# Down projection of the routed experts: fp32 matmuls replaced by three fp32r products, with the weights split two blocks ahead

## The chip, the cores and the metric

The kernel runs on one core of a Trainium2 chip. The metric is the device time of one execution in microseconds. Three runs of the kernel before gave 1855.33, 1856.21 and 1858.37 us, so the median is 1856.21 us.

## The reference, cut to what matters

A transformer block: convolution branch, neighbourhood attention, then a mixture of experts over 1024 tokens of width 1024, with 64 experts and 8 experts for each token. The tokens are sorted by expert and padded to blocks of 128 rows. What the change touches is the expert block:

```python
def expert_block(args):
    tok, w, e = args
    xb = h_pad[tok]                                                    # 128 x 1024
    y = (jax.nn.silu(xb @ w_gate[e]) * (xb @ w_up[e])) @ w_down[e]     # 1024 -> 256 -> 1024
    return y * w[:, None].astype(y.dtype)
```

The sum of the weighted `y` rows of a token, and a shared expert, are added to the residual. All of it is float32.

## The kernel before, in words

Everything is written in raw instructions with semaphores; the order on each engine is the order in the code. The first half of the span (up to about 900 us) computes convolution, attention, router and shared expert. From there on runs the loop over expert blocks (`all_blocks`, L555): four bodies written out, then a loop whose pass holds four bodies. Here it executes 92 bodies. An expert owns one block or several in a row.

Body b does this, engine by engine:

- TensorE (`body` at the end of its stream): `turn_x` (L391, eight transposes of the gathered rows of block b+2), `down` (L421, block b), `turn_h` (L411, two transposes of the hidden rows of block b+1), `gate_up` (L404, block b+2). `gate_up` already works with three fp32r products for each fp32 one: the high part of x by the high part of w, high by low and low by high. `down` is plain fp32: four matmuls of 128x128 by 128x512, which the profile shows as eight.
- ScalarE: silu of block b+1 (L568), loads of expert numbers into registers (`expert_of`, L319), `x_hi` of block b+2 (L544, two pieces of 512 columns), half of `w_hi` for block b+3 (L443, two pieces of 1024 columns), its half of the output rows of block b (L1224), the copy of the turned hidden rows (L548), the second half of `w_hi`.
- VectorE: `weigh` (L684: silu times up times routing weight, block b+1), index copies (L669, L1477), `x_lo` of block b+2 (L675), its half of the output rows (L1478), and the four pieces of `w_lo` for block b+3 (L449). A piece of `w_lo` waits for its piece of `w_hi`.
- GpSimd: gather of the rows of block b+4 (L315), scatter-add of the output rows of block b (L809). A scatter waits for the landing of the scatter before it.
- SyncE: for each expert two loads of 1 MB (`main<-w_gate`, `main<-w_up`, L284) and one of 1 MB (`main<-w_down`, L288). The loads of an expert are issued when `w_lo` of the expert two before it is done (the raw gate and up weights have two buffers) and after the loads before have landed; w_down has four buffers.

`w_hi` and `w_lo` are made only where block b+3 is the first block of its expert: the pieces stand behind a branch (`first_block`, L435) that compares the expert numbers of b+3 and b+2. So ScalarE loads two expert numbers in each body and VectorE three.

`gate_up` of block b+2 waits for `x_hi`, `x_lo` and both parts of its weights. `turn_h` of block b+1 waits for `weigh`.

## Time and profile before

| | us |
|---|---|
| median of 3 runs | 1856.21 (1855.33 to 1858.37) |
| profiled execution, own time | 1855.08 |
| span of its records | 1853.2 |
| busy: TensorE / weight loads | 1788.0 (96%) / 1260.8 (68%) |
| busy: VectorE | 1035.9 (56%) |
| busy: ScalarE | 710.1 (38%) |
| busy: GpSimd | 271.8 (15%) |
| L421, down, 736 matmuls | 331.2 |
| granted TensorE clock, mean of the span | 0.992 of full speed |

The busy time of an engine is the union of its instructions. Ends of matmuls are modelled and overlap, so the mean of one matmul (593 ns at L421) is longer than the distance from one start to the next. Waits are named by what ended them. Register loads and other instructions of an engine's sequencer are not counted as busy; the view of one source line lists them. The 736 matmuls of L421 are 8 for each of 92 bodies.

### The profile page before, as it was taken

To read this page: it belongs to the slowest core of one execution; us is meant where nothing else is said; L and a number is where in the kernel's file an instruction comes from. 1 tells how busy PE (TensorE), PEld (TensorE's weight loads), DVE (VectorE), ACT (ScalarE), POOL (GpSimd) and SP (SyncE) were. 2 spreads that over 40 slices of the span, in tenths; PEclk is the share of its full clock that TensorE was granted. 3 is DMA by queue.
4 is the path that set the end of the run, shared out by engine and by line. 5 is a ranking of instruction groups with operands and counts; after the bars stand their busy time and mean duration, and the time that the engine had idled before them with its cause. 6 is when DMAs were issued, how large, how long until landed. Compare 5 with 4: busy or idle time off the path is not lost.

```text
span 1853.2 us, 28900 instructions
## 1 busy us (share of the span) xinstructions
PE 1788.0 (96%) x7675; PEld 1260.8 (68%) x7676; DVE 1035.9 (56%) x1847; ACT 710.1 (38%) x1240; POOL 271.8 (15%) x210
## 2 busy tenths in 40 slices
PE   6999998999999999899899999999999999999998
PEld 5788865687888645445567667677676676776675
DVE  5389668676322125555455667645465565576553
ACT  5212347514311112100344556444444454465442
POOL 0000000000000000000122232233322222222232
PEclk9999989999999999999999999999999999999999
DMA  4211111011141211510487889977777888789973
GB/s 156 91 46 46 40 29 41 7 52 35 51 153 51 105 73 57 204 40 23 173 279 264 288 280 370 357 251 249 237 270 269 272 286 290 253 299 357 350 255 48
DMA packets 99223, 324.21 MB, mean 175 GB/s; under 512 B 15392, under 2 KB 48288, under 8 KB 74208
## 3 DMA queue, kind: packets, MB, share of 16 engines
q1 hardware_dynamic: 68816, 241.89, 34.3%
q0 software_dynamic: 28048, 73.20, 16.7%
q10 hardware_dynamic: 2304, 8.39, 1.1%
q8 instruction: 34, 0.56, 0.1%
q14 instruction: 21, 0.17, 0.0%
HBM read 299.02 MB, written 56.89 MB: 192 GB/s over the span
## 4 chain that ended last, share of the span: by engine, by line
PE 87%; DMA 6%; DVE 3%; ACT 2%; issue 1%; SPq 0%; ACTq 0%; DVEq 0%
PE ps L404 24%; PE ps L421 15%; PE ps L930 14%; PE ps L959 6%; DMA main<-w_up 5%; PE ps L843 5%; PE ps L874 5%; PE ps L391 4%; PE ps L948 3%; PE ps L856 2%; PE ps L383 2%; PE ps L1015 1%; PE ps L411 1%; PE ps L361 1%; ACT probs L529 1%
## 5 line engine op out<-in xcount | busy, mean ns | idle before, releaser
L421 PE MATMUL ps<-main,rest 128*128 x736 | 331.2, 593 | 0.0
L449 DVE TENSOR_TENSOR w_lo<-main,w_hi (+1 forms) x256 | 296.7, 1219 | 26.2 <-ACT w_hi L443 26.1
L404 PE MATMUL ps<-w_hi,x_hi 128*128 (+1 forms) x752 | 301.5, 401 | 4.5 <-DVE x_lo L675 3.5
L404 PE MATMUL ps<-w_hi,x_lo 128*128 (+1 forms) x752 | 294.4, 392 | 0.0
L404 PE MATMUL ps<-w_lo,x_hi 128*128 (+1 forms) x752 | 293.7, 391 | 0.0
L443 ACT ACTIVATE w_hi<-main (+1 forms) x256 | 257.0, 1061 | 37.4 <-SPq L294 36.5
L421 PEld LDWEIGHTS ps<-main,rest 128*128 128x128 f32 x736 | 132.7, 190 | 132.2 <-issue 132.2
L684 DVE SCALAR_TENSOR_TENSOR rest<-rest,ps 128x256 f32<-128x256 f32 x93 | 61.9, 666 | 193.4 <-ACT rest L568 192.7
L675 DVE TENSOR_TENSOR x_lo<-ps,x_hi 128x512 fp32r<-128x512 f32 x188 | 121.1, 686 | 82.0 <-ACT x_hi L544 82.0
L404 PEld LDWEIGHTS ps<-w_hi,x_hi 128*128 128x128 f32 x752 | 141.7, 188 | 33.1 <-issue 6.6
L404 PEld LDWEIGHTS ps<-w_hi,x_lo 128*128 128x128 f32 x752 | 141.3, 188 | 30.1
L404 PEld LDWEIGHTS ps<-w_lo,x_hi 128*128 128x128 f32 x752 | 141.6, 188 | 26.9
L315 POOL DMA_INDIRECT rest<-h_rows,rest x96 | 104.4, 1088 | 361.3 <-DVE rest L684 153.6
L588 DVE SCALAR_TENSOR_TENSOR conv_u<-conv_in,sml,conv_u 128x1024 f32<-128x1024 f32 x120 | 153.8, 1282 | 2.6
L568 ACT ACTIVATE rest<-ps 128x256 f32<-128x256 f32 x93 | 35.7, 384 | 290.9 <-PE ps L404 290.9
L544 ACT ACTIVATE x_hi<-ps 128x512 fp32r<-128x512 f32 x188 | 102.0, 595 | 107.5 <-PE ps L391 84.0
L809 POOL DMA_INDIRECT out<-slot_mem,rest x46 | 81.8, 1778 | 222.6 <-DMA out<-rest 132.1
L959 PE MATMUL ps<-wo_sb,merged 128*128 128x512 f32 x256 | 111.1, 593 | 0.0
L809 POOL DMA_INDIRECT out<-rest x46 | 79.2, 1721 | 199.7 <-DMA out<-slot_mem,rest 89.4
L391 PE MATMUL ps<-cst,rest 128*128 128x128 f32 x752 | 98.3, 274 | 4.6 <-DVE x_lo L675 4.6
L930 PE MATMUL ps<-hT_hi,g_hi 128*128 128x512 f32 x256 | 101.0, 395 | 0.7 <-DVE at_lo L624 0.7
L391 PEld LDWEIGHTS ps<-cst,rest 128*128 128x128 f32 x752 | 88.3, 141 | 17.4 <-issue 5.3
(238 smaller groups left out, 2510.9 us busy)
## 6 DMA issues: line engine op xcount, KB each, us to landing
main<-w_gate SPq DMA_DIRECT2D x64, 1024.0 KB, 6.9
main<-w_up SPq DMA_DIRECT2D x64, 1024.0 KB, 9.7
main<-w_down SPq DMA_DIRECT2D x64, 1024.0 KB, 11.7
g_raw<-w_in SPq DMA_DIRECT2D x16, 512.0 KB, 3.8
x_first<-x SPq DMA_DIRECT2D x8, 512.0 KB, 8.0
ag_raw<-w_in SPq DMA_DIRECT2D x8, 512.0 KB, 7.0
wo_sb<-w_o SPq DMA_DIRECT2D x1, 4096.0 KB, 15.4
main<-x SPq DMA_DIRECT2D x8, 512.0 KB, 3.3
```

The costliest lines, as they stand in the source:

```text
L315: pool.indirect_dma_start(rows_in[u], None, h2_rows, bass.IndirectOffsetOnAxis(ap=idx_g[:, u:u + 1], axis=0), bounds_check=last_token, oob ...
L391: mm = pe.transpose(ps[k // 4][:, P * (k % 4):P * (k % 4) + P], rows_in[u][:, k * P:(k + 1) * P], ident)
L404: mm = pe.matmul(ps[2 + par][:, :], xp[:, cols], gu_cols(wp, e, k), start=(k == 0 and i == 0), stop=(k == KD - 1 and i == 2))
L421: mm = pe.matmul(ps[4 + n][:, :], hsT2[par][:, P * k:P * k + P], dn_cols(e, k, n), start=(k == 0), stop=(k == KF - 1))
L443: act.activation(w_hi[:, bass.ds((e % 2) * GU + j * PIECE, PIECE)], raw_gu[:, bass.ds((e % NGU) * GU + j * PIECE, PIECE)], ACT.Copy).then_ ...
L449: dve.tensor_tensor(w_lo[:, bass.ds((e % 2) * GU + j * PIECE, PIECE)], raw_gu[:, bass.ds((e % NGU) * GU + j * PIECE, PIECE)], w_hi[:, bass ...
L544: act.activation(x_hi[:, D * par + 512 * j:D * par + 512 * j + 512], ps[j][:, :], ACT.Copy).then_inc(s["xT_hi"], 1)
L588: dve.scalar_tensor_tensor(out=conv_u[:, c, :], in0=src, scalar=w, in1=conv_u[:, c, :], op0=ALU.mult, op1=ALU.add).then_inc(s["conv_step"], 1)
L675: dve.tensor_tensor(x_lo[:, D * par + 512 * j:D * par + 512 * j + 512], ps[j][:, :], x_hi[:, D * par + 512 * j:D * par + 512 * j + 512], A ...
L809: pool.indirect_dma_start(out, bass.IndirectOffsetOnAxis(ap=named, axis=0), y_sb[u % 2], None, bounds_check=last_token, oob_is_err=False, ...
L930: mm = pe.matmul(ps[2 * (it % 2) + b][:, :], wp[:, k, :], xp[:, k, 512 * n:512 * n + 512], start=(k == 0 and i == 0), stop=(k == kk - 1 an ...
L959: mm = pe.matmul(ps[2 * (i % 2) + n][:, :], merged[:, k, P * i:P * i + P], wo_sb[:, k, 512 * n:512 * n + 512], start=(k == 0), stop=(k == ...
```

## The change

`down` becomes three fp32r products: `hsT_hi` by `dn_hi`, `hsT_hi` by `dn_lo`, `hsT_lo` by `dn_hi`. The high parts are made on ScalarE (a copy into fp32r), the low parts on VectorE (the value less its high part). For the weights this is `dn_split_hi` and `dn_split_lo`, in two pieces of 1024 columns each, behind the same kind of branch as the gate and up weights, in body b for block b+2. For the hidden rows `copy_hT` now writes `hsT_hi`, and `copy_hT_lo` is added on VectorE. `dn_lo` is written over the raw weights; `dn_hi` has two buffers. On VectorE the first two pieces of `w_lo` move ahead of the wait for `y_done`, the other two stay behind the output copy.

```diff
         def down(pe, b, par, e):
-            pe.wait_ge(s["dn_here"], e + 1)
-            pe.wait_ge(s["hsT_ev"], b + 2)
+            pe.wait_ge(s["dn_lo_ready"], DN_PIECES * e + DN_PIECES)
+            pe.wait_ge(s["hsT_lo_ready"], b + 2)
             pe.wait_ge(s["y_evA"], b + 1)
             pe.wait_ge(s["y_evD"], b + 1)
             for n in range(2):
                 for k in range(KF):
-                    mm = pe.matmul(ps[4 + n][:, :], hsT2[par][:, P * k:P * k + P], dn_cols(e, k, n), start=(k == 0), stop=(k == KF - 1))
+                    cols = slice(F * par + P * k, F * par + P * k + P)
+                    hi, lo = dn_cols(dn_hi, 2, e, k, n), dn_cols(dn_lo, NDN, e, k, n)
+                    for i, (hp, wp) in enumerate(((hsT_hi, hi), (hsT_hi, lo), (hsT_lo, hi))):
+                        mm = pe.matmul(ps[4 + n][:, :], hp[:, cols], wp, start=(k == 0 and i == 0), stop=(k == KF - 1 and i == 2))
             mm.then_inc(s["y_done"], 1)
...
+        def dn_split_hi(act, b, e, pieces):
+
+            act.wait_ge(s["dn_here"], e + 1)
+            for j in pieces:
+                act.activation(dn_hi[:, bass.ds((e % 2) * DN + j * DN_PIECE, DN_PIECE)], raw_dn[:, bass.ds((e % NDN) * DN + j * DN_PIECE, DN_PIECE)],
+                               ACT.Copy).then_inc(s["dn_hi_ready"], 1)
+
+        def dn_split_lo(dve, b, e, pieces):
+            for j in pieces:
+                dve.wait_ge(s["dn_hi_ready"], DN_PIECES * e + (1 + j))
+                dve.tensor_tensor(dn_lo[:, bass.ds((e % NDN) * DN + j * DN_PIECE, DN_PIECE)], raw_dn[:, bass.ds((e % NDN) * DN + j * DN_PIECE, DN_PIECE)],
+                                  dn_hi[:, bass.ds((e % 2) * DN + j * DN_PIECE, DN_PIECE)], ALU.subtract).then_inc(s["dn_lo_ready"], 1)
...
+        def copy_hT_lo(dve, b, par):
+
+            dve.wait_ge(s["hsT_hi_ready"], b + 1)
+            dve.tensor_tensor(hsT_lo[:, F * par:F * par + F], ps[7][:, 0:F], hsT_hi[:, F * par:F * par + F], ALU.subtract).then_inc(s["hsT_lo_ready"], 1)
...
             def body(b, u):
                 silu_act(act, b + 1, (u + 1) % 2)
-                e, e_before = expert_of(act, b + 3), expert_of(act, b + 2)
+                e, e_before, e_last = expert_of(act, b + 3), expert_of(act, b + 2), expert_of(act, b + 1)
                 copy_xT_act(act, b + 2, u % 2)
                 first_block(act, b + 3, e, e_before, split_hi, (0, 1))
                 act.wait_ge(s["y_done"], b + 1)
...
                 copy_hT(act, b + 1, (u + 1) % 2)
                 first_block(act, b + 3, e, e_before, split_hi, (2, 3))
+                first_block(act, b + 2, e_before, e_last, dn_split_hi, range(DN_PIECES))
...
             def body(b, u):
-                weigh(dve, b + 1, (u + 1) % 4, expert_of(dve, b + 1))
+                e_last = expert_of(dve, b + 1)
+                weigh(dve, b + 1, (u + 1) % 4, e_last)
                 next_rows(dve, b + 4, u)
                 copy_xT_dve(dve, b + 2, u % 2)
                 e, e_before = expert_of(dve, b + 3), expert_of(dve, b + 2)
+                first_block(dve, b + 3, e, e_before, split_lo, (0, 1))
                 dve.wait_ge(s["y_done"], b + 1)
                 if not (isinstance(b, int) and b < 2):
                     dve.wait_ge(s["y_out"], 16 * b - 16)
                 dve.tensor_copy(idx_s[:, u % 2:u % 2 + 1], idx_all[:, bass.ds(b, 1)]).then_inc(s["to_ready"], 1)
                 dve.tensor_copy(y_sb[u % 2][:, 512:1024], ps[5][:, :]).then_inc(s["y_evD"], 1)
-                first_block(dve, b + 3, e, e_before, split_lo, range(PIECES))
+                copy_hT_lo(dve, b + 1, (u + 1) % 2)
+                first_block(dve, b + 3, e, e_before, split_lo, (2, 3))
+                first_block(dve, b + 2, e_before, e_last, dn_split_lo, range(DN_PIECES))
```

The first blocks get their splits in front of the loop, in the same order (ScalarE: silu of block 0, `dn_hi` of block 0, `copy_hT`, `dn_hi` of block 1 if its expert is new, `w_hi` of block 2).

Three places in the order of the instructions. First ScalarE, start of a body of the loop: from silu (L568 before, L593 after) to `x_hi` (L544, L567). TENSOR_LOAD fetches one expert number, the ISA rows behind it work on the register. Before:

```order
L565 REGISTER_ALU
L568 ACTIVATE rest<-ps 128x256
L319 ISA
L319 TENSOR_LOAD rest
L319 ISA x2
L319 TENSOR_LOAD rest
L319 ISA x2
L544 ACTIVATE x_hi<-ps 128x512 x2
```

After:

```order
L590 REGISTER_ALU
L593 ACTIVATE rest<-ps 128x256
L326 ISA
L326 TENSOR_LOAD rest
L326 ISA x2
L326 TENSOR_LOAD rest
L326 ISA x2
L326 TENSOR_LOAD rest
L326 ISA x2
L567 ACTIVATE x_hi<-ps 128x512 x2
```

A third load stands between silu and `x_hi`.

Second VectorE, the rest of a body behind the output copy (L1478 before, L1517 after). Before, up to the second of four pieces:

```order
L1477 COPY rest<-rest 128x1
L1478 COPY rest<-ps 128x512
L435 COMPARE_AND_BRANCH
L448 ISA
L449 ISA
L449 TENSOR_TENSOR w_lo<-main,w_hi 128x1024
L448 REGISTER_ALU
L449 ISA
L449 TENSOR_TENSOR w_lo<-main,w_hi 128x1024
```

After, from the same copies, with the second piece of `w_lo` and the second of `dn_lo` left out:

```order
L1516 COPY rest<-rest 128x1
L1517 COPY rest<-ps 128x512
L706 TENSOR_TENSOR hsT_lo<-ps,hsT_hi 128x256
L445 COMPARE_AND_BRANCH
L458 ISA
L459 ISA
L459 REGISTER_ALU
L459 TENSOR_TENSOR w_lo<-main,w_hi 128x1024
...
L445 COMPARE_AND_BRANCH
L471 ISA
L472 ISA x2
L472 TENSOR_TENSOR dn_lo<-main,dn_hi 128x1024
```

`hsT_lo` and, behind a branch of its own, the two pieces of `dn_lo` are new; two pieces of `w_lo` now stand ahead of these copies.

Third TensorE, `down` from its wait on (L421 before, L431 after). Before:

```order
L421 ISA
L421 MATMUL ps<-main,rest 128x512
L421 ISA
L421 MATMUL ps<-main,rest 128x512
L421 ISA
L421 MATMUL ps<-main,rest 128x512
L421 ISA
L421 MATMUL ps<-main,rest 128x512
```

After, the first six of twelve:

```order
L431 ISA
L431 MATMUL ps<-dn_hi,hsT_hi 128x512
L431 ISA
L431 MATMUL ps<-dn_lo,hsT_hi 128x512
L431 MATMUL ps<-dn_hi,hsT_lo 128x512
L431 ISA
L431 MATMUL ps<-dn_hi,hsT_hi 128x512
L431 ISA
L431 MATMUL ps<-dn_lo,hsT_hi 128x512
L431 MATMUL ps<-dn_hi,hsT_lo 128x512
```

Four fp32 matmuls (eight in the profile) become twelve fp32r ones.

## Rows read from the trace of the kernel before

**Rows 1.** Windows: us, busy of PE, PEld, DVE, ACT, POOL, clock, DMA share, GB/s.
```profile
1178.00:1478.00 300.00, 299.90 (x1259) 210.45 (x1258) 162.85 (x252) 137.68 (x222) 87.33 (x61) 1.00 0.81 268
1478.00:1745.00 267.00, 262.99 (x1095) 183.00 (x1094) 161.02 (x236) 134.79 (x210) 71.64 (x51) 1.00 0.89 303
```

**Rows 2.** Chain of waits, 1400 to 1500 us: start, us, what.
```profile
1402.89 5.47 PE ps L404 x24
...
1409.24 3.44 PE ps L421 x8
```

**Rows 3.** Timeline of one body: start, us, engine, line, what, idle before.
```profile
1408.21 1.03 PE L391 MATMUL ps<-cst,rest 128*128 128x128 f32 x8
...
1410.04 1.08 ACT L544 ACTIVATE x_hi<-ps 128x512 fp32r<-128x512 f32 x2 [1.25 <-PE ps L391]
...
1410.66 1.29 DVE L675 TENSOR_TENSOR x_lo<-ps,x_hi 128x512 fp32r<-128x512 f32 x2 [1.05 <-ACT x_hi L544]
...
1411.01 2.00 ACT L443 ACTIVATE w_hi<-main  x2
...
1412.65 0.48 PE L404 MATMUL ps<-w_hi,x_hi 128*128 x1
...
1413.01 0.68 DVE L1478 COPY rest<-ps 128x512 f32<-128x512 f32 x1
...
1413.61 4.62 DVE L449 TENSOR_TENSOR w_lo<-main,w_hi  x4
...
1418.21 1.04 PE L391 MATMUL ps<-cst,rest 128*128 128x128 f32 x8
```

**Rows 4.** Timeline of a body with late x_hi.
```profile
1468.25 1.03 PE L391 MATMUL ps<-cst,rest 128*128 128x128 f32 x8
...
1470.87 1.08 ACT L544 ACTIVATE x_hi<-ps 128x512 fp32r<-128x512 f32 x2 [2.04 <-issue]
...
1473.04 0.49 PE L404 MATMUL ps<-w_hi,x_hi 128*128 x1
```

**Rows 5.** Timeline of a body with early x_hi.
```profile
1659.41 1.04 PE L391 MATMUL ps<-cst,rest 128*128 128x128 f32 x8
1659.62 0.38 ACT L568 ACTIVATE rest<-ps 128x256 f32<-128x256 f32 x1 [2.39 <-PE ps L404]
...
1660.86 1.08 ACT L544 ACTIVATE x_hi<-ps 128x512 fp32r<-128x512 f32 x2 [0.86 <-PE ps L391]
```

**Rows 6.** Line L319 on ScalarE's sequencer: count, ns min/median/max, first and last start.
```profile
L319 ACTq FUSED_REGOPS  x296: 46/152/163, 906.9 to 1836.5; - x148
L319 ACTq TENSOR_LOAD <-rest x186: 272/281/1466, 906.6 to 1836.2; - x186
```

**Rows 7.** Waits, 920 to 1850 us: us in total, times, longest.
```profile
ACT x_hi L544 <- PE ps L391: 83.3, 80, 1.4
...
ACT x_hi L544 <- issue: 9.6, 6, 2.0
```

**Rows 8.** Timeline in a long run of new experts.
```profile
1708.86 2.01 ACT L443 ACTIVATE w_hi<-main  x2 [5.86 <-SPq L294]
...
1710.16 2.36 DVE L449 TENSOR_TENSOR w_lo<-main,w_hi  x2 [4.42 <-ACT w_hi L443]
...
1711.52 2.00 ACT L443 ACTIVATE w_hi<-main  x2
1713.41 0.38 ACT L568 ACTIVATE rest<-ps 128x256 f32<-128x256 f32 x1
...
1715.01 0.66 DVE L684 SCALAR_TENSOR_TENSOR rest<-rest,ps 128x256 f32<-128x256 f32 x1
...
1717.09 0.49 PE L404 MATMUL ps<-w_hi,x_hi 128*128 x1 [0.93 <-DVE x_lo L675]
...
1720.21 2.01 ACT L443 ACTIVATE w_hi<-main  x2 [5.44 <-SPq L294]
```

**Rows 9.** Groups of instructions by line: count, busy us, mean ns, idle before.
```profile
L449 DVE TENSOR_TENSOR w_lo<-main,w_hi x252 | 292.1, 1219 | 26.2 <-ACT w_hi L443 26.1
```

More of the change, by code:

```diff
@@ L46 @@
 PIECE = GU // PIECES
+DN_PIECES = 2
+DN_PIECE = DN // DN_PIECES
 MAXBLK = T * TOP_K // P + EXP
@@ L164, in build @@
         rb_row = bias_t[:, 1152:1216]
-        blk_i = bias_t[:, 1216:1352].bitcast(I32)
-        end_i = bias_t[:, 1352:1416].bitcast(I32)
+        blk_i = bias_t[:, 3464:3600].bitcast(I32)
+        end_i = bias_t[:, 3600:3664].bitcast(I32)
         nb_i = bias_t[:, 1416:1480].bitcast(I32)
-        idx_g = bias_t[:, 1480:1488].bitcast(I32)
-        idx_s = bias_t[:, 1488:1496].bitcast(I32)
+        idx_g = bias_t[:, 3664:3672].bitcast(I32)
+        idx_s = bias_t[:, 3672:3680].bitcast(I32)
         idx_all = bias_t[:, 3328:3328 + MAXBLK + 8].bitcast(I32)
@@ L172, in build @@
         hsT2 = [bias_t[:, 2048 + F * i:2048 + F * (i + 1)] for i in range(2)]
+        hs_b = [bias_t[:, 3072:3072 + F], gate_row[:, 0:F]]
+        hsT_hi = parts("hsT_hi", 36992, 2 * F)
+        hsT_lo = nc.alloc_sbuf_tensor_at("hsT_lo", [P, 2 * F], F32R, offset=gate_at + 4 * F)[:, :]
+        dn_lo = parts("dn_lo", NGU * GU, NDN * DN)
+        dn_hi = parts("dn_hi", 32768, 2 * DN)
         silu2 = [bias_t[:, 2560 + F * i:2560 + F * (i + 1)] for i in range(2)]
@@ L210, in build @@
             tail_ready idx_ready pair_ready pair_done tok_w_out xg_in0 xg_in1 xg_in2 xg_in3 xT_done xT_hi xT_lo gu_done silu_ready hs_ready
-            hsT_done hsT_ev y_done y_evA y_evD y_out to_ready gl0 gl1 dl0 dl1 dl2 dl3 gu_here dn_here w_hi_ready w_lo_ready acc_first acc_out weight_ready""".split()}
+            dn_hi_ready dn_lo_ready hsT_done hsT_hi_ready hsT_lo_ready y_done y_evA y_evD y_out to_ready gl0 gl1 dl0 dl1 dl2 dl3 gu_here dn_here w_hi_ready w_lo_ready acc_first acc_out weight_ready""".split()}
         w_in_k = w_in.rearrange("(k p) n -> p k n", p=P)
@@ L408, in turn_h @@
             pe.wait_ge(s["hs_ready"], b + 2)
-            pe.wait_ge(s["hsT_ev"], b + 1)
+            pe.wait_ge(s["hsT_lo_ready"], b + 1)
             for k in range(KF):
-                mm = pe.transpose(ps[7][:, P * k:P * k + P], hs2[par][:, P * k:P * k + P], ident)
+                mm = pe.transpose(ps[7][:, P * k:P * k + P], hs_b[par][:, P * k:P * k + P], ident)
             mm.then_inc(s["hsT_done"], 1)
         def down(pe, b, par, e):
-            pe.wait_ge(s["dn_here"], e + 1)
-            pe.wait_ge(s["hsT_ev"], b + 2)
+            pe.wait_ge(s["dn_lo_ready"], DN_PIECES * e + DN_PIECES)
+            pe.wait_ge(s["hsT_lo_ready"], b + 2)
             pe.wait_ge(s["y_evA"], b + 1)
@@ L425, in gu_cols, with dn_cols @@
             return w[:, bass.ds((e % 2) * GU + k * F, KD * F + F)].rearrange("p (a f) -> p a f", f=F)[:, ::KD, :]
-        def dn_cols(e, k, n):
-            return raw_dn[:, bass.ds((e % NDN) * DN + (k * D + 512 * n), 512)]
+        def dn_cols(w, ring, e, k, n):
+            return w[:, bass.ds((e % ring) * DN + (k * D + 512 * n), 512)]
         def first_block(eng, b, e, e_before, split, pieces):
@@ L547, in copy_hT @@
             act.wait_ge(s["hsT_done"], b + 2)
-            act.activation(hsT2[par], ps[7][:, 0:F], ACT.Copy).then_inc(s["hsT_ev"], 1)
+            if not (isinstance(b, int) and b < 2):
+                act.wait_ge(s["y_done"], b - 1)
+            act.activation(hsT_hi[:, F * par:F * par + F], ps[7][:, 0:F], ACT.Copy).then_inc(s["hsT_hi_ready"], 1)
         def store_acc(act, j):
@@ L683, in weigh @@
                 dve.wait_ge(s["hsT_done"], b)
-            dve.scalar_tensor_tensor(out=hs2[par].rearrange("p (k q) -> p q k", k=KF), in0=silu2[par].rearrange("p (q k) -> p q k", k=KF),
+            dve.scalar_tensor_tensor(out=hs_b[par].rearrange("p (k q) -> p q k", k=KF), in0=silu2[par].rearrange("p (q k) -> p q k", k=KF),
                                      scalar=rows_in[u][:, bass.ds(D + e, 1)], in1=ps[2 + par][:, F:2 * F].rearrange("p (q k) -> p q k", k=KF),
@@ L1204, in _ @@
             nblk = act.value_load(end_i[0:1, EXP - 1:EXP], min_val=0, max_val=MAXBLK)
-            act.sem_inc(s["hsT_ev"], 1)
             act.sem_inc(s["y_evA"], 1)
@@ L1212, in _ @@
             silu_act(act, 0, 0)
+            act.wait_ge(s["tok_w_out"], 16)
+            first_block(act, 0, 0, None, dn_split_hi, range(DN_PIECES))
             copy_hT(act, 0, 0)
+            first_block(act, 1, e1, 0, dn_split_hi, range(DN_PIECES))
             first_block(act, 2, expert_of(act, 2), e1, split_hi, range(PIECES))
@@ L1460, in _ @@
             dve.sem_inc(s["hs_ready"], 1)
+            dve.sem_inc(s["hsT_lo_ready"], 1)
             dve.sem_inc(s["y_evD"], 1)
@@ L1466, in _ @@
             weigh(dve, 0, 0, 0)
+            first_block(dve, 0, 0, None, dn_split_lo, range(DN_PIECES))
+            copy_hT_lo(dve, 0, 0)
+            first_block(dve, 1, e1, 0, dn_split_lo, range(DN_PIECES))
             first_block(dve, 2, expert_of(dve, 2), e1, split_lo, range(PIECES))
             def body(b, u):
-                weigh(dve, b + 1, (u + 1) % 4, expert_of(dve, b + 1))
+                e_last = expert_of(dve, b + 1)
+                weigh(dve, b + 1, (u + 1) % 4, e_last)
                 next_rows(dve, b + 4, u)
```

## The prediction, made before the changed kernel was run

> **What bounds the kernel now.** I read the page first, then the chain of waits, then one body of the expert loop as a timeline, then the waits, and last the windows by stage. The change touches only the loop over expert blocks, 92 bodies from 917 us on. There TensorE is busy in all 300 us of one stretch and in all but 4 of the 267 of the next, VectorE in 54 to 60% and ScalarE in 46 to 50% [rows 1], and the chain is TensorE's own: 24 matmuls of L404 in 5.47 us, 8 of L421 in 3.44 us [rows 2]. One body lasts 10.00 us, from 1408.21 to 1418.21 [rows 3]. But look how near the next engine is. Counted from the start of a body, `x_hi` starts at 1.83 us, `x_lo` at 2.45 and ends at 3.74, and `gate_up` starts at 4.44 [rows 3]. In the late body `x_hi` starts at 2.62 and `gate_up` at 4.79, 2.17 us behind `x_hi` [rows 4]; that body is 0.35 us longer. So there are two rules for the start of `gate_up`: not before TensorE is through with `down` (4.44 today), and not before `x_hi` + 2.17. The second overtakes the first as soon as `x_hi` starts later than 2.27. A body's length is the start of `gate_up` + 5.56 (10.00 - 4.44).
>
> What sets `x_hi`? The waits name the transposes, 83.3 us in 80 times [rows 7]. In the early body `x_hi` starts at 1.45 [rows 5], in others at 1.83 [rows 3] and 2.62 [rows 4], although the eight transposes stand at the same place and take 1.03 us each time. The thing that varies is the pair of register loads between silu and `x_hi`: TENSOR_LOAD has a median of 281 ns and a maximum of 1466 [rows 6], and the late body has its idle time put down to "issue". So the loads, and not the transposes, set `x_hi` in nearly all bodies.
>
> **The change part by part.**
>
> Down, on TensorE. Twelve fp32r matmuls at 5.47/24 = 0.228 us are 2.74 us, against 3.44: 0.70 less [rows 2]. The earliest start of `gate_up` goes to 4.44 - 0.70 = 3.74. If nothing else were late, 92 x 0.70 = 64 us would go.
>
> The third register load on ScalarE. One load is TENSOR_LOAD 0.281 + FUSED_REGOPS 0.152 = 0.43 us without what lies between them [rows 6]; that is the lower end, 0.45 with a first gap. In the early body silu to `x_hi` takes 1.24 us for two loads, the wait and the issue [rows 5]: 0.62 each as the upper end. I take 0.54. Added to it comes the load's own scatter. The mean idle time before `x_hi` is (83.3 + 9.6)/86 = 1.08 [rows 7]; with silu at 0.21 [rows 5] and 0.38 long the mean start is 1.67, 0.22 above the early body's 1.45, that is 0.1 for each load. So the mean start of `x_hi` becomes 1.67 + 0.54 + 0.10 = 2.31, and `gate_up` starts at 2.31 + 2.17 = 4.48. That is 0.04 later than today's 4.44, less some 0.02 that late bodies already cost: 0.02 later. The 0.70 us that `down` gives are all waited away, in each body. With the ends of the load, 0.45 + 0.05 and 0.62 + 0.15, `gate_up` starts at 4.34 and 4.61, a body 0.12 shorter or 0.15 longer. In the loop's ordinary bodies (72, see below) this is +1.5 us, from -9 to +11.
>
> The Trainium skill, page "DMA: Bandwidth & Descriptors", section "Latency and other measured facts", gives a tensor_load a floor of about 600 ns. The row shows 281 in the median, half of that, so here the row decides; by the page a body would come out 0.3 us longer than I have it, near the fourth case below.
>
> The splits of w_down. They fall into body b when block b+2 opens an expert. Of 252/4 = 63 sets of `w_lo` [rows 9] one lies ahead of the loop and 62 in the 92 bodies. Read body by body on the timeline of VectorE, the 62 stand in 28 runs of adjacent bodies: 12 of one, 10 of two, 4 of three, one of 7 (from 1098 us) and one of 11 (from 1619 us). The split of w_down comes one body later than that of gate and up, so a body holds both only from the second of a run on.
> - VectorE in such a body: `x_hi` 2.31, `x_lo` 0.62 behind it [rows 3], from 2.93 to 4.22, `w_hi` at 2.31 + 0.97 = 3.28 [rows 3] and the first `w_lo` 1.30 behind it [rows 8], at 4.58. Pieces come 1.13 apart, (4.62 - 1.22)/3 [rows 3, 9]. Two `w_lo` 2.27, output copy 0.66 (1413.01 to 1413.61 [rows 3] and 0.06 for the index copy), `hsT_lo` 0.45 (between half of an `x_lo` piece, 0.32, and a whole one, 0.65 [rows 3]), two `w_lo` 2.27, two `dn_lo` 2.27, branches 0.2: the end is at 12.70. The next body starts at 10.02, so `weigh` starts 2.68 into it. From `weigh` to `gate_up` it takes 1717.09 - 1715.01 = 2.08 when VectorE runs without a pause [rows 8]: `gate_up` at 4.76, 0.28 later than 4.48. After that a body costs VectorE about 9.9, less than TensorE's 10.02, and nothing more is added. 14 short runs of two or three: 14 x 0.3 = 4 us.
> - ScalarE in such a body: silu to `x_hi` 2.10, to `w_hi` 0.97 [rows 3], to the second pair of `w_hi` 2.66 (1708.86 to 1711.52), that pair 1.89 (to 1713.41) [rows 8], two `dn_hi` the same, 0.3 for the branches: 9.8, against a body of 10.02. With the scatter of the loads the two meet now and then; I put 0.2 on each of some 15 such bodies, 3 us.
>
> The two long runs, 8 + 12 bodies. Here `w_hi` waits for the weights: it starts at 1708.86 and 1720.21, 11.35 apart, with 5.86 and 5.44 us of waiting in front [rows 8]. The bytes don't change, so neither does this beat. What changes is the way from the last `w_hi` to `weigh`: today 1715.01 - 1708.86 = 6.15. After: 1.30 + 2.27 + 0.66 + 0.45 + 2.27 + 2.27 + 0.2 = 9.4. Each of the two runs ends 3.3 us later, 6.5 us together (0 if the loads get ahead, 10 if they start later too). The start of the loop costs about 0.5 us for `hsT_lo` of block 0.
>
> The rest hides. `dn_hi` and `dn_lo` of block b+2 are due at `down` two bodies later. The output copy on VectorE stands behind two pieces of `w_lo` and comes about 2 us later, but `down` of the next body needs it only 4 us after that. The order of the expert's loads on SyncE is kept.
>
> Sum: 1.5 + 4 + 3 + 6.5 + 0.5 = 15.5 us more. Against the profiled execution's own 1855.1 this gives 1870.6; the median of the runs stands 1.1 higher than that execution, so 1871.7, rounded to 1872 us.
>
> **The rivals.**
>
> Second case, faster: the third load doesn't count, because the waits are right and the transposes set `x_hi`. For it speaks the name in [rows 7]; against it 1.45, 1.83 and 2.62 with equal transposes. Then `x_hi` keeps its starts (mean 1.67, `gate_up` at 3.84 by the mean, a little later by the scatter: 3.9), 72 x 0.55 = 40 us go; VectorE then binds in runs (end at 12.0, next body at 9.4, `gate_up` by 0.8 later once in each of 14 runs, and 0.5 in further bodies), +13, the long runs +5: -21, so 1835 us.
>
> Third case, even: the load costs its lower end, 0.45, with little scatter: -9 + 4 + 2 + 5 + 0.5 = about 0 to +3 us, 1856 to 1859.
>
> Fourth case, much slower: the loads take longer once three stand in a row. The third costs 0.9 instead of 0.64, midway between the 0.62 of a load in the early body and the 2.62 - 1.45 = 1.17 that the late body's loads lost [rows 4, 5]: `gate_up` at 4.7, +0.26 x 92 = 24 more, with ScalarE's sum at 10.1 to 10.3 us now binding in all runs: about 1896. What decides is silu to `x_hi`: from 2.3 us on ScalarE alone is longer than TensorE's body.
>
> Fifth: all additions hide and the whole 64 us come: 1792. It needs `x_hi` before 1.57 in every body; even today the mean is 1.67.
>
> **How the numbers follow.** The main case has 0.58, the second 0.16, the third 0.11, the fourth 0.12, the fifth 0.03. Bounds of the main case: the load term -9 to +11, the long runs 0 to 10, the runs 3 to 12, so 1856 to 1890. The range for 8 in 10 reaches into the second and the fourth case: 1838 to 1895. A measurement of this kernel tells apart about 0.2%, 3.7 us. Slower: 0.58 less a twentieth, all of the fourth and a third of the third: 0.73. Same: the rest of the main case and half of the third, 0.09. Faster: 0.18.
>
> **What would show it.** In the changed profile: twelve matmuls of L431 in 2.7 to 2.8 us; TENSOR_LOAD of L326 on ScalarE some 278 times instead of 186; `x_hi` at about 2.0 in an undisturbed body and 2.3 in the mean; idle time of TensorE of about 0.7 us before `gate_up`, released by `x_lo`, in almost every body, and bodies of 10.0 us; the busy time of TensorE some 60 us lower. In the run of eleven the beat stays at 11.35 and w_hi to weigh takes 9.4. I am wrong if `x_hi` starts at 1.45 as before, with bodies of 9.3 to 9.6 us, or if TensorE waits for `dn_lo` at L431.

## The result, and the profile of the changed kernel

The changed kernel takes 1871.10 us, the median of five runs (1868.58 to 1876.94), against 1855.52 us for the kernel before (five runs, 1854.74 to 1858.37). The ratio is 1.0082 with a 95% interval of 1.0065 to 1.0099: slower by 0.8%. The profiled execution took 1872.25 us with a span of 1870.1 us, 16.9 us more than the span before.

The engines of the changed kernel, from its page (busy us, share of the span, instructions):

```profile
PE 1754.2 (94%) x8043; PEld 1331.9 (71%) x8044; DVE 1207.4 (65%) x2068; ACT 829.6 (44%) x1368; POOL 287.5 (15%) x210
```

And the groups of its page that the change touches (busy us, mean ns of one | idle time before it, and who ended most of it):

```profile
L411 PE MATMUL ps<-w_hi,x_hi 128*128 (+1 forms) x752 | 305.2, 406 | 49.7 <-DVE x_lo L700 25.5
...
L472 DVE TENSOR_TENSOR dn_lo<-main,dn_hi (+1 forms) x128 | 150.9, 1221 | 4.9 <-ACT dn_hi L466 3.7
L431 PE MATMUL ps<-dn_hi,hsT_hi 128*128 x368 | 151.4, 411 | 0.2 <-issue 0.2
```

TensorE is busy 33.8 us less than before (1788.0 before), so work did leave it. But in front of `gate_up` (L411) it now stands idle for 49.7 us. `down` (L431) waits for almost nothing: the new splits are never late for the product that they are made for.

The same two stretches as in [rows 1], in the changed kernel (us, busy of PE, PEld, DVE, ACT, POOL, clock, DMA share, GB/s):

```profile
1178.00:1478.00 300.00, 286.45 (x1373) 231.65 (x1372) 211.10 (x315) 169.90 (x256) 89.01 (x61) 1.00 0.79 261
1478.00:1745.00 267.00, 247.72 (x1174) 199.07 (x1173) 206.84 (x296) 167.81 (x243) 78.18 (x52) 0.99 0.88 299
```

TensorE has gaps of 13.6 us in the first stretch, where it had 0.1. VectorE has 48 us more work and ScalarE 32.

What TensorE waited for in the expert loop, 920 to 1850 us (waiting instruction, releaser: us in total, times, longest):

```profile
PE ps L411 <- DVE x_lo L700: 25.5, 29, 1.6
PE ps L411 <- issue: 13.4, 32, 1.3
PE ps L411 <- ACT w_hi L453: 6.9, 7, 1.5
```

These waits count too little, because the ends of matmuls are modelled: a short wait is covered by the modelled end of the matmul before it. So I read start against start. Here is an undisturbed body, which began at 1384.99 us (start, us, engine, line, what, idle before), in the way of [rows 3]:

```profile
1384.99 1.03 PE L398 MATMUL ps<-cst,rest 128*128 128x128 f32 x8
...
1386.95 1.09 ACT L567 ACTIVATE x_hi<-ps 128x512 fp32r<-128x512 f32 x2 [1.39 <-PE ps L398]
...
1387.58 1.29 DVE L700 TENSOR_TENSOR x_lo<-ps,x_hi 128x512 fp32r<-128x512 f32 x2 [1.18 <-ACT x_hi L567]
...
1388.61 0.38 PE L418 MATMUL ps<-cst,gate_row 128*128 128x128 f32 x2
...
1389.13 0.49 PE L411 MATMUL ps<-w_hi,x_hi 128*128 x1
...
1394.70 1.03 PE L398 MATMUL ps<-cst,rest 128*128 128x128 f32 x8
```

`x_hi` starts 1.96 us into the body and `gate_up` 4.14. TensorE started its last transpose of the hidden rows at 3.74. It waits 0.4 us, and the body takes 9.71 us, where TensorE's own work alone would allow 9.3.

The next body, from 1394.70 us, shows the second cost:

```profile
1395.54 2.35 DVE L472 TENSOR_TENSOR dn_lo<-main,dn_hi  x2
1397.81 0.67 DVE L714 SCALAR_TENSOR_TENSOR rest<-rest,ps 128x256 f32<-128x256 f32 x1
...
1398.37 1.28 DVE L700 TENSOR_TENSOR x_lo<-ps,x_hi 128x512 fp32r<-128x512 f32 x2
...
1400.29 0.49 PE L411 MATMUL ps<-w_hi,x_hi 128*128 x1 [1.31 <-DVE x_lo L700]
```

The two pieces of `dn_lo` run past the end of the body before, so `weigh` (L714) starts 3.11 us into this one, `x_lo` ends at 4.95, and `gate_up` starts at 5.59. This body takes 11.16 us.

I took the first 91 of the 92 bodies of both traces apart by the prediction's own rules. A body is the start of `gate_up` plus 5.56. That start is the largest of TensorE's own floor (4.44 before, 3.74 after), `x_hi` + 2.17, and the end of `x_lo` + 0.26. TensorE loads an expert number too, ahead of `down` and ahead of `gate_up`. The long runs are the 20 bodies of the runs of seven and eleven experts. All numbers are us in sum:

| | ordinary, before | ordinary, after | long runs, before | long runs, after |
|---|---|---|---|---|
| bodies | 71 | 71 | 20 | 20 |
| at TensorE's floor (10.006 and 9.302 each) | 710.4 | 660.4 | 200.1 | 186.0 |
| `x_hi` late | 1.0 | 40.9 | 0.7 | 9.2 |
| `weigh`, and so `x_lo`, late | 0.0 | 13.1 | 5.3 | 13.1 |
| TensorE's own load or `w_hi` late | 0.1 | 3.2 | 0.0 | 1.4 |
| behind the start of `gate_up` | 0.0 | 0.8 | 0.1 | 4.7 |
| sum | 711.5 | 718.5 | 206.2 | 214.5 |

The change took 64.1 us off the floor, and 79.2 us of lateness came in its place: 48.4 by `x_hi`, 20.9 by `weigh`, 4.5 by TensorE's own register load or a late `w_hi`, 5.4 behind `gate_up`. With 1.5 us at the start of the loop and 0.1 at its end that is the 16.9 us of the span, up to rounding.

The 1.5 us at the start are TensorE's clock. The last `gate_up` ahead of the loop starts at 912.02 us, as it did before (912.00), but its 24 matmuls take 6.88 us from the first start to the last, and 5.36 before. The windows from its start, first of the changed kernel, then of the kernel before:

```profile
912.02:914.30 2.28, 2.28 (x5) 1.81 (x6) 2.03 (x4) 1.83 (x3) 0.00 (x0) 0.50 0.01 4
```
```profile
912.00:914.30 2.30, 2.30 (x10) 1.91 (x11) 0.43 (x1) 1.76 (x2) 0.00 (x0) 1.00 0.01 4
```

The granted clock is 0.50, the lower of its two levels (1.2 and 2.4 GHz), against 1.00, though TensorE was busy for 2.13 of the 4.00 us ahead of it in the one kernel and for 2.12 in the other. In before_load3 below, whose only difference from the kernel before is an unused load, these matmuls take 6.87 us as well, and in other kernels of this study 5.34. So the 1.5 us can't be put down to the splits; what decides it is open.

### The profile page after: what moved, and what is told of

The parts are those of the page before. It is cut to its first block, busy times and chain, and to the rows that moved or that the text cites. A ratio compares the mean times of both kernels' runs of the same rounds, so it can differ in the third digit from the quotient of the medians.

```text
span 1870.1 us, 31713 instructions
## 1 busy us (share of the span) xinstructions
PE 1754.2 (94%) x8043; PEld 1331.9 (71%) x8044; DVE 1207.4 (65%) x2068; ACT 829.6 (44%) x1368; POOL 287.5 (15%) x210
## 4 chain that ended last, share of the span: by engine, by line
PE 65%; DMA 13%; DVE 7%; issue 6%; ACT 5%; ACTq 2%; DVEq 2%; SPq 0%; POOLq 0%
PE ps L411 16%; PE ps L960 14%; PE ps L989 6%; DMA main<-w_up 6%; PE ps L431 5%; PE ps L873 5%; PE ps L904 5%; DMA out<-rest 4%; DMA out<-slot_mem,rest 3%; PE ps L978 3%; PE ps L886 2%; DVE w_lo L459 2%; PE ps L398 2%; PE ps L390 2%; ACT w_hi L453 1%
## 5 line engine op out<-in xcount | busy, mean ns | idle before, releaser
L411 PE MATMUL ps<-w_hi,x_hi 128*128 (+1 forms) x752 | 305.2, 406 | 49.7 <-DVE x_lo L700 25.5
L459 DVE TENSOR_TENSOR w_lo<-main,w_hi (+1 forms) x256 | 301.5, 1220 | 65.8 <-ACT w_hi L453 61.2
L411 PE MATMUL ps<-w_hi,x_lo 128*128 (+1 forms) x752 | 295.9, 393 | 0.0
L411 PE MATMUL ps<-w_lo,x_hi 128*128 (+1 forms) x752 | 295.7, 393 | 0.0
L453 ACT ACTIVATE w_hi<-main (+1 forms) x256 | 257.6, 1066 | 15.2 <-SPq L301 14.7
L411 PEld LDWEIGHTS ps<-w_hi,x_hi 128*128 128x128 f32 x752 | 142.6, 190 | 98.3 <-issue 71.2
L567 ACT ACTIVATE x_hi<-ps 128x512 fp32r<-128x512 f32 x188 | 102.2, 596 | 148.0 <-PE ps L398 73.9
L411 PEld LDWEIGHTS ps<-w_hi,x_lo 128*128 128x128 f32 x752 | 142.5, 189 | 30.8
L411 PEld LDWEIGHTS ps<-w_lo,x_hi 128*128 128x128 f32 x752 | 142.7, 190 | 27.1
L472 DVE TENSOR_TENSOR dn_lo<-main,dn_hi (+1 forms) x128 | 150.9, 1221 | 4.9 <-ACT dn_hi L466 3.7
L431 PE MATMUL ps<-dn_hi,hsT_hi 128*128 x368 | 151.4, 411 | 0.2 <-issue 0.2
L322 POOL DMA_INDIRECT rest<-h_rows,rest x96 | 109.1, 1137 | 268.6 <-DVE rest L1456 88.3
L431 PE MATMUL ps<-dn_hi,hsT_lo 128*128 x368 | 144.4, 392 | 0.0
L431 PE MATMUL ps<-dn_lo,hsT_hi 128*128 x368 | 143.9, 391 | 0.0
L466 ACT ACTIVATE dn_hi<-main (+1 forms) x128 | 128.8, 1063 | 1.2 <-SPq L306 0.7
L839 POOL DMA_INDIRECT out<-slot_mem,rest x46 | 87.7, 1908 | 260.1 <-DMA out<-rest 106.2
L839 POOL DMA_INDIRECT out<-rest x46 | 84.2, 1830 | 256.7 <-DMA out<-slot_mem,rest 118.4
L593 ACT ACTIVATE rest<-ps 128x256 f32<-128x256 f32 x93 | 35.6, 383 | 193.4 <-PE ps L411 193.2
L1188 ACT ACTIVATE slot_mem<-ps 128x512 f32<-128x512 f32 x32 | 19.1, 598 | 206.9 <-PE ps L960 206.9
## 6 DMA issues: line engine op xcount, KB each, us to landing
main<-w_up SPq DMA_DIRECT2D x64, 1024.0 KB, 10.1
```

What stands on the lines that cost most here:

```text
L322: pool.indirect_dma_start(rows_in[u], None, h2_rows, bass.IndirectOffsetOnAxis(ap=idx_g[:, u:u + 1], axis=0), bounds_check=last_token, oob ...
L411: mm = pe.matmul(ps[2 + par][:, :], xp[:, cols], gu_cols(wp, e, k), start=(k == 0 and i == 0), stop=(k == KD - 1 and i == 2))
L431: mm = pe.matmul(ps[4 + n][:, :], hp[:, cols], wp, start=(k == 0 and i == 0), stop=(k == KF - 1 and i == 2))
L453: act.activation(w_hi[:, bass.ds((e % 2) * GU + j * PIECE, PIECE)], raw_gu[:, bass.ds((e % NGU) * GU + j * PIECE, PIECE)], ACT.Copy).then_ ...
L459: dve.tensor_tensor(w_lo[:, bass.ds((e % 2) * GU + j * PIECE, PIECE)], raw_gu[:, bass.ds((e % NGU) * GU + j * PIECE, PIECE)], w_hi[:, bass ...
L466: act.activation(dn_hi[:, bass.ds((e % 2) * DN + j * DN_PIECE, DN_PIECE)], raw_dn[:, bass.ds((e % NDN) * DN + j * DN_PIECE, DN_PIECE)], AC ...
```

## The experiments

Theory A: the third register load, in front of `x_hi` on ScalarE, holds each body, and the splits on VectorE hold `weigh` in runs of new experts. Theory B: the splits are all of it. Later theories are named where they come up. Each run also took new executions of the kernel before, and its ratio is to those.

### The third load moved behind the copies (load_late)

```diff
-e, e_before, e_last = expert_of(act, b + 3), expert_of(act, b + 2), expert_of(act, b + 1)
+e, e_before = expert_of(act, b + 3), expert_of(act, b + 2)
 ...
+e_last = expert_of(act, b + 1)
 first_block(act, b + 2, e_before, e_last, dn_split_hi, range(DN_PIECES))
```

> The changed kernel with one thing moved: on ScalarE the third expert number is loaded right ahead of the branch for dn_hi, at the end of the body, and no longer between silu and x_hi. Nothing is left out. Theory A (the third load in front of x_hi takes back what down gives): x_hi goes back from 1.97 to 1.44 us into an undisturbed body, gate_up starts at 3.75 to 3.9 instead of 4.14, an ordinary body lasts 9.3 to 9.5 us instead of 9.72. In runs of new experts VectorE's work then binds harder, so of the 40 us of the term some 15 come back: total 1846 us (1838 to 1855). Theory B (the splits on VectorE are the cost, the load only lies beside them): no change, 1868 us or more, gate_up waits for x_lo because weigh is late and not because of x_hi.

Measured: 1844.91 us (1842.73 to 1845.54), ratio 0.9936 (0.9919 to 0.9954). That lies in theory A's range, and theory B falls. One load in another place is worth 26 us, and the change now pays. A body of its trace, from 1372.36 us:

```profile
1372.36 1.03 PE L398 MATMUL ps<-cst,rest 128*128 128x128 f32 x8
...
1373.80 1.09 ACT L567 ACTIVATE x_hi<-ps 128x512 fp32r<-128x512 f32 x2 [0.85 <-PE ps L398]
...
1376.11 0.47 PE L411 MATMUL ps<-w_hi,x_hi 128*128 x1
...
1381.68 0.49 PE L398 MATMUL ps<-cst,rest 128*128 128x128 f32 x3
```

`x_hi` starts at 1.44 us, `gate_up` at 3.75, the body takes 9.32. Summed over the loop, the lateness by `x_hi` falls from 50.1 to 5.4 us. But of these 44.7 us only 26.4 arrive: lateness by `weigh` rises from 26.2 to 39.1 and what is lost behind `gate_up` from 5.5 to 12.3.

### A fourth load, unused (load4)

```diff
 e, e_before, e_last = expert_of(act, b + 3), expert_of(act, b + 2), expert_of(act, b + 1)
+expert_of(act, b + 1)
```

> The changed kernel with a fourth load of an expert number on ScalarE between silu and x_hi; its value is not used. Theory A: every load there is worth 0.53 us as long as x_hi sets gate_up. x_hi at 2.50 in an undisturbed body, gate_up at 4.67, body 10.24 instead of 9.72; in bodies in which weigh is late nothing is added. Total +30 to +42 us: 1906 us. Theory B: +0 to +5 us.

Measured: 1955.54 us (1947.40 to 1962.87), ratio 1.0525 (1.0481 to 1.0568). The direction is theory A's, the size is more than twice its number. Undisturbed bodies are as expected, with `x_hi` at 2.50. But in the mean `x_hi` moved by 1.03 us, from 2.11 to 3.14, not by 0.53. The fourth load of a body takes 577 ns in the mean, with 41 of 92 over 350 ns, where the first takes 382. One slow case, around 1022 us (two rows of SyncE's queue from the timeline, then the two register loads that begin at 1022.8):

```profile
1021.85 0.33 SPq L291 DMA_DIRECT2D main<-w_gate  x1
1022.27 0.39 SPq L291 DMA_DIRECT2D main<-w_up  x1
```
```profile
L326 ACTq TENSOR_LOAD <-rest x1: 934/934/934, 1022.8 to 1022.8; - x1
```
```profile
L784 SPq TENSOR_LOAD <-rest x1: 1106/1106/1106, 1022.8 to 1022.8; - x1
```

Of ScalarE's loads over 500 ns in this kernel 56% overlap a register load of SyncE, of those under 350 ns 5%. In the changed kernel it is 43% (6 of 14) and 1%, in the kernel before 26% and 14%. But in load_late none of the 12 loads over 500 ns overlaps one of SyncE, and in late_carried none of 10. So SyncE's load is at most a part of what makes a load slow; no run here moved it by itself, and the cause of the slow loads stays open.

The second part of the surprise is TensorE's clock. Windows of load4, in one body from 1053.47 us:

```profile
1053.47:1059.70 6.23, 4.09 (x23) 3.14 (x21) 4.89 (x7) 2.50 (x5) 2.08 (x2) 1.00 1.03 339
1059.70:1063.90 4.20, 4.14 (x11) 3.29 (x12) 3.37 (x6) 4.20 (x6) 0.00 (x0) 0.59 1.00 420
```

TensorE waited in front of `gate_up` (2.20 us by the record, here for `w_hi`), started it, and then eight of its matmuls stood 0.43 us apart instead of 0.23; the granted clock of that window is 0.59, so part of it was at 1.2 GHz and the rest at 2.4. That costs 8 x 0.20 = 1.6 us. It happened in 14 bodies of this kernel, all with `gate_up` at 5.86 us or later: 22 us in sum. Six other bodies with so late a start kept the full clock.

### An unused third load in the kernel before (before_load3)

```diff
 e, e_before = expert_of(act, b + 3), expert_of(act, b + 2)
+expert_of(act, b + 1)
```

> The kernel before with a third load of an expert number on ScalarE between silu and x_hi; its value is not used. Theory A: x_hi at 1.97 in an undisturbed body, but gate_up can't start before 4.44 because of the fp32 down, and 1.97 + 2.17 = 4.14 lies below it. Only bodies with a late load get longer: +2 to +8 us, 1860 us. If the load costs its 0.53 us wherever it stands, +45 us, 1900 us.

Measured: 1868.80 us (1867.10 to 1872.88), ratio 1.0073 (1.0052 to 1.0095). `x_hi` moves from 1.72 to 2.27 us in the mean, 0.55, and because the floor of 4.44 covers it up to 2.27, only its scatter shows: 12.8 us of lateness instead of 1.7. The loss is above the range that I gave. Of the 13.5 us by which its profiled span is longer, 10.2 lie in the loop and 3.1 ahead of it, 1.5 of these by the clock at the loop's start. So a load that nobody uses makes the kernel before nearly as slow as the whole change did.

### No splits of w_down in the loop (no_split)

```diff
-hi, lo = dn_cols(dn_hi, 2, e, k, n), dn_cols(dn_lo, NDN, e, k, n)
+hi = lo = dn_hi[:, k * D + 512 * n:k * D + 512 * n + 512]
 ...
-first_block(dve, b + 2, e_before, e_last, dn_split_lo, range(DN_PIECES))
+first_block(dve, b + 2, e_before, e_last, dn_skip_lo, range(DN_PIECES))
```

ScalarE's splits are replaced in the same way; the branches, loads and semaphores stay. The kernel leaves out the splits in the loop, and `down` multiplies by one expert's high part in all three products, so its output is not the reference's.

> The changed kernel without the splits of w_down inside the loop: ScalarE and VectorE keep the branch and the waits and only count the semaphores on, and down multiplies with the high part of expert 0 in all three products (this part of the computation is left out). The three loads in front of x_hi stay. It prices the splits. Theory A: the waits for a late weigh (26 us in the trace, with 10 more behind them) mostly go, the wait for x_hi stays and spreads to the bodies that had a late weigh: undisturbed body 9.72 also in runs, total -22 us: 1849 us (1842 to 1857). Theory B: the splits are all of it, 1815 us or less.

Measured: 1856.82 us (1851.45 to 1860.86), ratio 0.9997 (0.9983 to 1.0012). At the edge of theory A's range, 14 us under the changed kernel, and theory B falls. In the profiled loops the difference is 19.9 us. The lateness by `weigh` is gone (26.2 to 0.3 us) and that by `x_hi` still there (45.0). But 10.5 us came back behind `gate_up`. TensorE's waits in its loop say for what:

```profile
PE ps L398 <- DMA rest<-h_rows,rest: 13.5, 10, 2.2
```

TensorE now waits for gathered rows: the DMA engines have become the next limit.

### Late load and no splits (late_no_split)

> The changed kernel with the third register load right ahead of the dn_hi splits, and without the loop's splits of w_down (the down product multiplies three times by the high part of expert 0, so its output is not the reference's). Theory A (two causes that add: the third load ahead of x_hi makes 50 us of x_hi's lateness, VectorE's dn_lo splits make 26 us of weigh's lateness, and in the long runs the weights' DMA sets a body of 11.2 to 11.5 us whatever the engines do): both lateness terms vanish, x_hi mean 1.5 us, gate_up near its floor of 3.74 us, ordinary bodies 9.3 us, the long runs unchanged; 1815 us (1808 to 1824). Theory B (the load alone is the cause, and the splits cost next to nothing once it is away): the time of the kernel with the late load, 1845 us (1840 to 1850).

Measured: 1838.33 us (1835.91 to 1840.81), ratio 0.9888 (0.9867 to 0.9910). Both theories miss, and theory A by 23 us. Its two lateness terms did vanish as it said (8.4 and 6.9 us in sum). What it had wrong is that nothing else would move. The waits of TensorE in its loop:

```profile
PE ps L398 <- DMA rest<-h_rows,rest: 24.9, 16, 3.5
```

In the 12 bodies from 1096 us on the kernel needs 124.6 us, the changed kernel 123.4 and load_late 123.9, although in an undisturbed body they differ by 0.4 us. Taken from the start of the loop, the first 30 bodies last 300.5 us here and 299.0 in load_late, and 300.5 in the kernel before, whose `down` is longer. What was gained lies in the 40 bodies behind them: 382.6 us here, 390.1 in load_late, 401.3 before. So the first 30 bodies, and the run of eleven, are held by something else; the last experiment shows by what.

### Numbers carried in registers (carried_act, late_carried, before_carried)

The loop's pass holds four bodies. Here an expert number is loaded once and kept for the bodies of the pass that need it:

```diff
+if u == 0:
+    held_act[1], held_act[2] = expert_of(act, b + 1), expert_of(act, b + 2)
+held_act[u + 3] = expert_of(act, b + 3)
-e, e_before, e_last = expert_of(act, b + 3), expert_of(act, b + 2), expert_of(act, b + 1)
+e, e_before, e_last = held_act[u + 3], held_act[u + 2], held_act[u + 1]
```

carried_act has this on ScalarE alone. late_carried has it on ScalarE, VectorE and TensorE, and the first body's third load right ahead of the `dn_hi` splits. before_carried is the kernel before with the same editing on the three engines.

> The changed kernel with ScalarE's three expert numbers loaded only in the first body of each pass of four, one new number in each of the other three (the other two carried in registers). Theory A (the loads ahead of x_hi are what delays it): in three bodies of four x_hi starts at the transposes' 1.1 to 1.4 us, in the first it stays at 2.35; the x_hi term falls from 50 us to about 20, and a bit under half of that is given back on VectorE and by the weights' DMA, as with the late load: 1854 us (1849 to 1859). Theory C (not the number of loads but some other thing between silu and x_hi sets x_hi): no gain, 1871 us (1868 to 1875).

> The changed kernel with the numbers carried within each pass of four on ScalarE, VectorE and TensorE, and in the first body of each pass ScalarE's third load right ahead of the dn_hi splits. Theory A: x_hi's lateness is gone as with the late load (1844.9 us), and fewer loads on VectorE and TensorE take a few us more of the lateness of weigh and of TensorE's own load behind turn_h; the long runs stay on the weights' DMA: 1841 us (1835 to 1846). Theory D (loads on VectorE's and TensorE's own sequencers are a good part of the lateness in runs of new experts): 1833 us or less.

> The kernel before with the numbers carried in the same way on ScalarE, VectorE and TensorE: the control that shows whether this editing helps any kernel of the kind. Theory A: its body has a floor of 10.006 us on TensorE, with x_hi late by only 1.7 us and weigh by 5 us in sum over all 91 bodies, so there is next to nothing to gain: 1852 us (1848 to 1856). Theory E (the loads cost everywhere, and the changed kernel's gain from moving one is a gain of the editing and not of the change): 1840 us or less.

Measured: carried_act 1848.07 us (1846.96 to 1852.12), ratio 0.9953 (0.9934 to 0.9971). Theory C falls; the time is 1 us below theory A's range. In most bodies `x_hi` starts at 1.07 us, and its lateness in sum is 16 us.

late_carried 1836.36 us (1832.14 to 1839.81), ratio 0.9876 (0.9850 to 0.9902): the fastest kernel of this study that computes everything, 1.2% under the kernel before and 1.9% under the changed one. It lies in theory A's range. Against load_late it saves 138 loads on each of ScalarE and VectorE, and 46 on TensorE, and its median is 8.5 us lower. That is between theory A (4 us) and theory D (12 us or more). In the profiled executions 4.4 us of it lie in the loop and 2.1 ahead of it, where load_late had the lower clock at the loop's start and late_carried had not (6.92 us and 5.34 for that `gate_up`). So the saved loads are worth some 4 us, as theory A had it; that part rests on one execution of each.

before_carried 1856.22 us (1851.70 to 1864.13), ratio 0.9993 (0.9974 to 1.0011). Theory E falls: `x_hi` moved up to 1.32 us in the mean, and nothing was gained; the time is just above theory A's range. The profiled execution is the slowest of its ten. In it the lateness by `x_hi` (1.7 us before) and by `weigh` (5.3) is gone, but TensorE waits for gathered rows in the two long runs, where the kernel before did not:

```profile
PE ps L391 <- DMA rest<-h_rows,rest: 8.3, 7, 2.1
```

The loads cost the kernel before next to nothing, since `down` covered them; they cost the changed one because `down` is shorter.

### The scatter without its rows (late_carried_no_scatter)

In late_carried ScalarE waits for the scatter before it may write the output rows again (us, times, longest):

```profile
ACT rest L1266 <- DMA out<-rest: 69.4, 23, 6.0
ACT slot_mem L1266 <- DMA out<-slot_mem,rest: 57.7, 24, 5.1
```

and with it the second half of `w_hi`, the `dn_hi` splits and what VectorE has behind them. One case, from the timeline of ScalarE and then of VectorE in the body from 1415.87 us and the next:

```profile
1423.31 0.60 ACT L1266 ACTIVATE rest<-ps 128x512 f32<-128x512 f32 x1 [3.40 <-DMA out<-rest]
...
1425.42 2.36 DVE L459 TENSOR_TENSOR w_lo<-main,w_hi  x2 [0.78 <-ACT w_hi L453]
1428.84 0.66 DVE L714 SCALAR_TENSOR_TENSOR gate_row<-rest,ps 128x256 f32<-128x256 f32 x1 [1.06 <-issue]
```

The output rows are copied 7.4 us into the body instead of 3.9, `w_lo` ends beyond its end, and `weigh` starts 3.66 us into the next, a body of 11.3 us. The experiment takes the rows' bytes away and leaves every instruction and wait:

```diff
-y_sb[u % 2], None, bounds_check=last_token, ...
+y_sb[u % 2], None, bounds_check=0, ...
```

> The kernel with the late load and the carried numbers, where the scatter's bound is set to row 0, so that the scatters are issued and waited for as before but move next to none of their rows (the output lacks the experts' sum and is not the reference's). In the kernel with the late load and carried numbers 24 of the 28 weighs that start over 2.3 us into a body come after a body whose copy of y starts over 1.5 us behind down's end, and in the long run the DMA engines are busy without a gap. Theory F (what is left of the gain is held by the DMA engines: the scatter of two blocks ago ends late, so the y copies, the splits behind them and weigh come late; and the long run is the weights' bytes and the rows' together): y copies follow down within 0.2 us in nearly all bodies, the lateness of weigh falls from 35 us to under 12, the long run's bodies from 11.3 us to 9.8 to 10.3; 1805 us (1795 to 1815). Theory G (VectorE's own sum of work in bodies with six splits holds it, and the late scatter only coincides): weigh's lateness stays above 25 us and the time at 1828 us or more.

Measured: 1794.57 us (1793.66 to 1796.81), ratio 0.9654 (0.9621 to 0.9687), 42 us under late_carried and a little under theory F's range. Theory G falls. ScalarE waits for no scatter any more, the lateness by `weigh` falls from 35.3 to 10.2 us, and what is lost behind `gate_up` from 14.7 to 0.5. The whole loop is 859.7 us, 13 above the 846.5 that TensorE's floor of 9.302 us allows. So the same splits on VectorE hide almost entirely once the scatters' bytes are gone. The last seven bodies of the run of eleven experts, first in late_carried, then here:

```profile
1649.84:1729.45 79.61, 69.67 (x323) 54.17 (x322) 65.61 (x89) 52.52 (x75) 21.00 (x15) 1.00 1.01 353
```
```profile
1624.84:1692.25 67.41, 66.97 (x324) 54.50 (x322) 64.78 (x89) 51.72 (x73) 30.79 (x14) 1.00 0.96 378
```

79.61/7 = 11.4 us a body against 67.41/7 = 9.6. Nothing else is changed, so the scatters' bytes are worth 1.7 us of every body there. The first 30 bodies, 299.0 us in load_late and 300.7 in late_carried, last 284.9 here. The run doesn't separate two ways in which the bytes cost time: a scatter that lands late holds ScalarE's and VectorE's output buffers, and its bytes hold back the weights and the gathered rows. A kernel with a third output buffer would tell them apart; none was run. The queue of gathers and scatters has 30.1% of the DMA engines' time in the first window and 12.9% in the second. The Trainium skill, page "DMA: Bandwidth & Descriptors", section "Specifications", gives a core a limit of some 358 GB/s from HBM. The first window's 353 GB/s, with the DMA engines busy throughout, lies near it; the second moves 378 at a share of 0.96, so the figure is not a hard end here, and that the first lies near it doesn't show that HBM set its pace.

## Why the prediction was right or wrong, point by point

**The time.** 1872.0 was predicted, 1871.1 measured. Two of its terms were each off by some 10 us, in opposite directions, so the closeness of the sum is in part luck. Two sums on the way don't come out as written: the bounds of the main case give some 1851 us at the lower end and not 1856, and the parts named for "slower" add up to 0.71 and not 0.73.

**`down` in 2.7 to 2.8 us, the floor 0.70 lower.** Right: undisturbed bodies of load_late take 9.32 us where the kernel before had 10.01.

**What sets `x_hi`.** Right, and shown: with the third load away the mean start of `x_hi` goes from 2.11 to 1.50 us and 26 us come; with a fourth it goes to 3.14. The name in the waits, the transposes, misled as said. Undisturbed, `x_hi` was predicted at about 2.0 and is at 1.96.

**The size of the load term.** Over-sized. The step "0.54 + 0.10 = 0.64, so the mean start becomes 2.31 and `gate_up` 4.48" is the one that failed: in the ordinary bodies the mean start is 2.14, that is 0.43 later than the 1.71 before, and not 0.64. Those bodies came out 10.1 us shorter by this term (50.0 off the floor, 39.9 more lateness), where +1.5 was predicted and -9 was my lower end. The reason is the row itself:

```profile
L326 ACTq TENSOR_LOAD <-rest x278: 273/279/1182, 906.4 to 1853.4; - x139
```

Of the 278 loads 24 take over 350 ns, of the 186 before it was 39. I let the scatter grow with the number of loads. Instead the first load of a body, over 350 ns in 30 of 92 bodies before, was so in 5 after. That it moved away from something that runs at that moment, because the body has another length, is my reading; no run shows what it is. The Trainium skill's floor of about 600 ns for a tensor_load (page "DMA: Bandwidth & Descriptors", section "Latency and other measured facts") isn't borne out by this row either, whose median is 279.

**The runs.** Under-sized: 14 x 0.3 for VectorE and 3 us for ScalarE, 7 together, against 17.1 measured in the ordinary bodies (13.1 by `weigh`, 3.1 by TensorE's load or `w_hi`, 0.8 behind `gate_up`). The step "`weigh` starts 2.68 into it" put it too early: in the body from 1394.70 us it is 3.11. VectorE's own work was nearly right: counted from the start of the body before, `weigh` starts at 12.82 us where its end was put at 12.70. But the next body starts after 9.71 us and not after 10.02, so the load term, put too high, made this one too small. And "from `weigh` to `gate_up` 2.08" left out TensorE's own register load. In that body it starts behind the late transposes of the hidden rows, takes 738 ns, and `gate_up` comes at 5.59 instead of the 5.21 that `x_lo` allows. Such a load costs nothing as long as the transposes are on time.

**The long runs.** 6.5 us predicted for both, 8.3 measured. The beat of the weights stayed: `w_hi` starts at 1708.68 and 1719.91, 11.23 apart (11.35 predicted). From `w_hi` to `weigh` it is 9.11 us (9.4 predicted), both from these rows:

```profile
1708.68 2.01 ACT L453 ACTIVATE w_hi<-main  x2 [3.15 <-SPq L301]
...
1719.91 2.00 ACT L453 ACTIVATE w_hi<-main  x2 [3.26 <-SPq L301]
```
```profile
1717.79 0.66 DVE L714 SCALAR_TENSOR_TENSOR gate_row<-rest,ps 128x256 f32<-128x256 f32 x1
```

The run of eleven became 6.3 us longer, not 3.3. Of these 6.3, 3.3 are a thing that I had not thought of, the clock, in two bodies with `gate_up` at 6.27 and 6.38 us. The windows of the first, from the start of its `gate_up`:

```profile
1719.87:1723.50 3.63, 3.63 (x11) 2.88 (x12) 2.29 (x3) 3.59 (x5) 0.48 (x1) 0.64 1.01 258
1723.50:1727.08 3.58, 3.58 (x16) 2.83 (x14) 3.58 (x7) 2.96 (x4) 0.62 (x1) 0.89 1.02 423
```

11 matmuls in the first half, 16 in the second; 1.6 us lost, twice. One more body, at 1162.87 us, waited 1.0 us for its gathered rows.

**The start of the loop.** 0.5 us was predicted for `hsT_lo` of block 0, and 1.5 measured. The step is wrong: the last `gate_up` ahead of the loop starts no later than before, so `hsT_lo` costs nothing there, and the 1.5 us are the lower clock shown above.

**What the profile would show.** I named idle time of about 0.7 us before `gate_up`, bodies of 10.0 us and TensorE's busy time some 60 us lower. It is 0.4 us in an undisturbed body, bodies of 9.7 and, in runs, 11 us, and 34 us lower. Part of the waits counts as busy through the modelled ends of matmuls, which is why starts are the better measure.

**The rivals.** The second, that the transposes set `x_hi`, is refuted by load_late. The fourth said that loads take longer when more stand in a row. In the changed kernel, with three, they did not; in load4, with four, they did, 428 ns in the mean against 311. But the number in a row can't be all of it: with three in the kernel before (before_load3) the first load of a body takes 451 ns and the other two 301 and 314. The fifth said that `x_hi` before 1.57 us would give the whole gain of some 60 us. That was too simple: late_carried has `x_hi` at 1.26 in the mean, with only 3 us of lateness by it, and gains 21 us over before, since the scatters and what waits behind them hold most of the rest. Only with the scatters' bytes away does the time get near that case's 1792, at 1794.6.
